# Channel sums of three convolution norms through one accumulated tile, and the gate product in four column strips

**Profiler page.** The page is one execution under the profiler, slowest core; times in us unless marked ns, Lnnn a source line. Parts: engine busy times, 40 slices in busy tenths (PEclk is TensorE's granted clock), DMA queues, the critical chain, the costliest instruction groups (busy, mean ns, idle before and its releaser), DMA issues.

```text
span 3248.0 us, 41139 instructions
## 1 busy us (share of the span) xinstructions
PE 3139.9 (97%) x14592; PEld 2528.6 (78%) x14592; DVE 1657.2 (51%) x3410; ACT 368.9 (11%) x899; POOL 77.8 (2%) x128
## 2 busy tenths in 40 slices
PE   8999999899888999989999999999999999999998
PEld 7788877788545886668888888888888888888876
DVE  7799232354556433136545544544454545455556
ACT  3000021111443002021000000000000000000013
POOL 0000000100012000000000000000000000000001
PEclk9999999999999999999999999999999999999999
DMA  7122223331118422631222321232232213213212
GB/s 229 53 77 67 79 66 105 118 122 48 52 30 284 156 79 95 226 123 66 90 65 72 107 81 58 84 104 77 65 92 89 90 52 103 83 55 108 86 49 94
DMA packets 299056, 306.92 MB, mean 94 GB/s; under 512 B 12680, under 2 KB 281612, under 8 KB 297023
## 3 DMA queue, kind: packets, MB, share of 16 engines
q1 hardware_dynamic: 293562, 280.38, 27.4%
q0 software_dynamic: 5376, 24.98, 2.2%
HBM read 291.36 MB, written 23.14 MB: 97 GB/s over the span
## 4 chain that ended last, share of the span: by engine, by line
PE 76%; DVE 2%; ACT 1%; issue 1%; DMA 0%; POOLq 0%; POOL 0%; DVEq 0%; SPq 0%; ACTq 0%
PE ps L956 58%; PE ps L1282 5%; PE ps L920 2%; PE ps L1646 2%; PE ps L925 2%; PE ps L1512 2%; PE ps L1321 1%; PE ps L1309 0%; PE ps L1310 0%; PE ps L1625 0%; ACT xT_region_b L1930 0%; PE ps L1251 0%; ACT xT_region_b L1748 0%; PE ps L1365 0%; PE ps L1563 0%
## 5 line engine op out<-in xcount | busy, mean ns | idle before, releaser
L956 PE MATMUL ps<-xT_region_b,weight_ring 128*128 128x272 f32 x2080 | 490.9, 392 | 1.1 <-DVE weight_ring L2186 1.1
L956 PEld LDWEIGHTS ps<-xT_region_b,weight_ring 128*128 128x128 f32 x2080 | 395.1, 190 | 82.9 <-issue 1.5
L956 PE MATMUL ps<-region_c,weight_ring 128*128 128x272 f32 x1664 | 401.4, 392 | 0.0
L956 PEld LDWEIGHTS ps<-region_c,weight_ring 128*128 128x128 f32 x1664 | 315.7, 190 | 65.3 <-issue 0.6
L925 PE MATMUL ps<-xT_region_b,weight_ring 128*128 128x272 f32 x1536 | 353.6, 393 | 2.7 <-DVE region_c L2154 1.1
L925 PEld LDWEIGHTS ps<-xT_region_b,weight_ring 128*128 128x128 f32 x1536 | 291.3, 190 | 63.6 <-issue 3.9
L956 PE MATMUL ps<-region_f 128*128 128x272 f32 x1408 | 336.9, 392 | 0.0
L956 PEld LDWEIGHTS ps<-region_f 128*128 128x128 f32 x1408 | 267.5, 190 | 55.1
L956 PE MATMUL ps<-region_f,weight_ring 128*128 128x272 f32 x960 | 229.9, 392 | 0.0
L1760 ACT ACTIVATE ext<-ps 128x272 f32<-128x272 f32 x100 | 39.7, 397 | 1625.9 <-PE ps L956 1614.0
L956 PEld LDWEIGHTS ps<-region_f,weight_ring 128*128 128x128 f32 x960 | 182.3, 190 | 37.7 <-issue 0.2
(11 more groups left out here) (393 smaller groups left out, 3609.9 us busy)
## 6 DMA issues: line engine op xcount, KB each, us to landing
weight_ring<-in_w_ffn_gate SPq DMA_DIRECT2D x44, 1024.0 KB, 5.0
weight_ring<-in_w_ffn_up SPq DMA_DIRECT2D x44, 1024.0 KB, 5.0
weight_ring<-in_w_in SPq DMA_DIRECT2D x36, 1024.0 KB, 5.2
weight_ring<-in_w_ffn_down SPq DMA_DIRECT2D x64, 512.0 KB, 4.1
weight_ring<-in_w_out SPq DMA_DIRECT2D x16, 1024.0 KB, 5.3
weight_ring<-in_w_ffn_down SPq DMA_DIRECT2D x32, 384.0 KB, 3.7
region_f<-in_cache_k_cmp SPq DMA_DIRECT2D x64, 128.0 KB, 2.0
region_f<-in_cache_v_cmp SPq DMA_DIRECT2D x64, 128.0 KB, 2.0
```

Of the source, the lines that this page charges most:

```text
L956: mm = pe.matmul(prod(k, r), lhs[:, t, :], rhs[:, t, :], start=(t == 0), stop=(t == m - 1))
```

**Old kernel.**

| what | value |
|---|---|
| median of three runs | 3250.27 us |
| the profiled execution | 3249.63 us |
| its span in the trace | 3248.0 us |
| TensorE busy | 3139.9 us (97%) |
| VectorE busy | 1657.2 us (51%) |
| ScalarE busy | 368.9 us (11%) |
| GpSimd busy | 77.8 us (2%) |
| chain that ended last, TensorE's share | 76% |

**Computes.**

```python
h = rmsnorm(x, norm_mix_g)
q, kc, vc, ks, vs, kw, vw, g, glu = jnp.split(h @ w_in, ...)      # 2048 -> 24 columns for g
gates = jax.nn.sigmoid(g + b_gate)
a, gate = jnp.split(glu, 2, axis=-1)
u = a * jax.nn.sigmoid(gate)
y = causal_dwconv(concat(prev, u), conv_w, conv_b)                # 1024 channels, width 31
mu = mean(y); var = mean(square(y - mu))                          # layernorm over 1024 channels
y = silu((y - mu) * rsqrt(var + EPS) * ln_g + ln_b)
o_conv = rmsnorm(y, grp_norm_conv_g)                              # mean of squares over 1024 channels
```

**Change tried.** For `lnmu`, GpSimd adds up the eight tiles of the convolution's output into `ACC`. For `lnvar` and `gconv`, ScalarE squares the tiles and VectorE adds them up, between its `input_first` and `input_middle` of the pair in question. TensorE then multiplies `ACC` once with ones, two products in place of sixteen for each norm. The `gconv` sum and its root move ahead of the group's transposes, which move behind product 4. The gate product accumulates four sets of four channel tiles into four strips of 32 partitions of one PSUM bank, ScalarE copies the four strips into `GPART`, and a product with the constant `gsum` adds them; this one stands in the middle of the first slab of `glu_group(1)`, which is taken out of the loop.

```diff
+    parts["gsum"] = q[:, None] % 32 == np.arange(GATES)[None, :]
...
-            def norm_sum(name, src=None, at=0):
-                _, base, n = NRM[name]
-                for kt in range(n):
...
-                    for h in range(2):
-                        mm = pe.matmul(PS[:, at + h, 0:HALF], ONES[:, :], t[:, h * HALF:(h + 1) * HALF],
-                                       start=(kt == 0), stop=(kt == n - 1))
-                    mm.then_inc(s_ss, 1)
+            def norm_sum(name):
+                pe.wait_ge(s_xad, ADDED[name])
+                for h in range(2):
+                    mm = pe.matmul(PS[:, 6 + h, 0:HALF], ONES[:, :], ACC[:, h * HALF:(h + 1) * HALF], start=True, stop=True)
+                mm.then_inc(s_ss, 1)
...
-                for kt in range(KT):
+                for m in range(4):
                     for h in range(2):
-                        mm = pe.matmul(PS[0:GATES, 2 + h, 0:HALF], WG[:, kt, :], HTL[:, kt, h * HALF:(h + 1) * HALF],
-                                       start=(kt == 0), stop=(kt == KT - 1))
+                        for j in range(4):
+                            mm = pe.matmul(PS[32 * j:32 * j + GATES, 2 + h, 0:HALF], WG[:, 4 * m + j, :],
+                                           HTL[:, 4 * m + j, h * HALF:(h + 1) * HALF], start=(m == 0), stop=(m == 3))
+                mm.then_inc(s_gm, 1)
+
+            def gate_sum():
+                pe.wait_ge(s_gs, 1)
+                for h in range(2):
+                    mm = pe.matmul(PS[0:GATES, 2 + h, 0:HALF], cst("gsum"), GPART[:, h * HALF:(h + 1) * HALF], start=True, stop=True)
                 mm.then_inc(s_gm, 1)
...
                     if j == 1:
-                        pe.wait_ge(s_gs, 1)
+                        pe.wait_ge(s_gs, 2)
...
+                    if type(i) is int and j == 0:
+                        for kt in range(KT):
+                            if kt == KT // 2:
+                                gate_sum()
...
                 if g == 2:
-                    norm_sum("lnvar", at=6)
+                    norm_sum("lnvar")
+                if g == 3:
+                    norm_sum("gconv")
+
+            def rows_beside(g):
+                if g == 3:
+                    pe.wait_ge(s_rt, 3)
                 if g >= 3:
                     for tt in range(5):
...
-                if g == 3:
-                    turned(pe, jobs["kvtok"] + 5)
-                    norm_sum("gconv", at=6)
...
                 input_product(q, 4, QWS[0], QTS[0])
+                if k == 0:
+                    rows_beside(g)
...
+            for j in range(4):
+                ins = act.activation(halves(GPART[32 * j:32 * j + GATES, :]), PS[32 * j:32 * j + GATES, 2:4, 0:HALF], ACT.Copy)
+            ins.then_inc(s_gs, 1)
+            act.wait_ge(s_gm, 2)
...
+            def squares_added(name, which):
+                before = ADDED[name] - (CT - 1)
+                for kt in range(1, CT):
+                    dve.wait_ge(s_sq, which * CT + kt + 1)
+                    dve.wait_ge(s_xad, before + kt - 1)
+                    dve.tensor_tensor(ACC, ACC, SQ[kt % 2], ALU.add).then_inc(s_xad, 1)
...
             input_first(2)
+            squares_added("lnvar", 0)
             input_middle(2)
...
             input_first(4)
+            squares_added("gconv", 1)
             input_middle(4)
...
+            for kt in range(1, CT):
+                pool.wait_ge(s_cv, kt + 1)
...
+                pool.tensor_tensor(ACC, ACC if kt > 1 else MIX[:, CT, :], MIX[:, CT + kt, :], ALU.add).then_inc(s_xad, 1)
```

More of the change, by code:

```diff
@@ L355, in hybrid_step @@
         SQ = [EX[:, k, 0:TOK] for k in range(2)]
+        ACC = flat(RC, 14 * TOK, TOK)
+        GPART = flat(RC, 15 * TOK, TOK)
+        ADDED = {"lnmu": KT - 1 + CT - 1, "lnvar": KT - 1 + 2 * (CT - 1), "gconv": KT - 1 + 3 * (CT - 1)}
         def bank(k):
@@ L1094, in glu_group @@
                     if j == 1:
-                        pe.wait_ge(s_gs, 1)
+                        pe.wait_ge(s_gs, 2)
                     w = RING[:, j, 0:KT * P].rearrange("p (t n) -> p t n", t=KT)
+                    if type(i) is int and j == 0:
+                        for kt in range(KT):
+                            if kt == KT // 2:
+                                gate_sum()
+                            for h in range(2):
+                                mm = pe.matmul(PS[:, h, 0:HALF], w[:, kt, :], HTL[:, kt, h * HALF:(h + 1) * HALF],
+                                               start=(kt == 0), stop=(kt == KT - 1))
+                        mm.then_inc(s_used[0], 1)
+                        continue
                     tile(j, KT, lambda kt: w[:, kt, :], hrhs(HTL)).then_inc(s_used[j], 1)
             first_group()
-            with pe.Fori(1, 4) as i:
+            glu_group(1)
+            with pe.Fori(2, 4) as i:
                 glu_group(i)
@@ L1138, in beside_qkv @@
                     turned(pe, end_of("gsmp"))
-                    norm_sum("lnmu", lambda kt: MIX[:, CT + kt, :], at=6)
+                    norm_sum("lnmu")
                 if g == 2:
-                    norm_sum("lnvar", at=6)
+                    norm_sum("lnvar")
[4 more added lines that the diff above has]
+                    pe.wait_ge(s_rt, 3)
                 if g >= 3:
@@ L1232, in _ @@
             pe.wait_ge(s_ps[3], PGR["out"])
-            beside_qkv(5)
+            rows_beside(5)
             def second_layer(p_):
@@ L1760, in first_product, with squares @@
                 act.activation(X1, prod(k, 0), ACT.Copy).then_inc(s_part, 1)
-            def squares(name, src, ready, pair=0):
-                _, base, n = NRM[name]
-                for kt in range(n):
+            def squares(name, which, src, ready):
+                before = ADDED[name] - (CT - 1)
+                for kt in range(CT):
                     ready(kt)
[L1767 to L1773, removed]
+                    if kt >= 3:
+                        act.wait_ge(s_xad, before + kt - 2)
+                    act.activation(SQ[kt % 2] if kt else ACC, src(kt), ACT.Square).then_inc(s_sq, 1)
+                act.wait_ge(s_ss, which)
+                act.wait_ge(s_rs, ROOTS[name])
+                act.activation(halves(SG[:, :]), PAIR[3], ACT.Sqrt, bias=cst("eps"), scale=1.0 / CCH).then_inc(s_rt, 1)
             def late_squares(which, ready):
@@ L1811, in _ @@
             act.wait_ge(s_gm, 1)
+            act.wait_ge(s_ones, 2)
+            for j in range(4):
+                ins = act.activation(halves(GPART[32 * j:32 * j + GATES, :]), PS[32 * j:32 * j + GATES, 2:4, 0:HALF], ACT.Copy)
+            ins.then_inc(s_gs, 1)
+            act.wait_ge(s_gm, 2)
             act.wait_ge(s_wg, 48)
@@ L1846, in _ @@
                         if g == 2 and k == 0:
-                            squares("lnvar", lambda kt: MIX[:, CT + kt, :], lambda kt: act.wait_ge(s_mu, kt + 1), pair=3)
+                            squares("lnvar", 2, lambda kt: MIX[:, CT + kt, :], lambda kt: act.wait_ge(s_mu, kt + 1))
                         if g == 2 and k == 1:
@@ L1852, in _ @@
                         if g == 3 and k == 0:
+                            squares("gconv", 3, lambda kt: MIX[:, CT + kt, :], lambda kt: act.wait_ge(s_y, kt + 1))
                             act.wait_ge(s_ust, 16 * (1 + NB))
                             turned_rows(0)
-                            squares("gconv", lambda kt: MIX[:, CT + kt, :], lambda kt: act.wait_ge(s_y, kt + 1), pair=3)
                     continue
@@ L2383, in _ @@
             input_weight_sums(1)
-            dve.wait_ge(s_ss, NRM["lnmu"][1] + CT)
+            dve.wait_ge(s_ss, 1)
             own.step(dve.tensor_scalar(halves(RS[:, :]), PAIR[3], 1.0 / CCH, None, ALU.mult))
@@ L3019, in _ @@
             pool.memset(ONES[:, :], 1.0).then_inc(s_ones, 1)
+            pool.memset(GPART, 0.0).then_inc(s_ones, 1)
             stores = [0]
@@ L3025, in store @@
                     stores[0] += 1
+            for kt in range(1, CT):
+                pool.wait_ge(s_cv, kt + 1)
+                if kt > 1:
+                    pool.wait_ge(s_xad, KT - 1 + kt - 1)
+                pool.tensor_tensor(ACC, ACC if kt > 1 else MIX[:, CT, :], MIX[:, CT + kt, :], ALU.add).then_inc(s_xad, 1)
             turned(pool, end_of("ucap"))
```

**Forecast.** TensorE was taken to bound the input projection. Norm sums 22.3, the group norm's wait 2.9 and the gate product 8.4, less 1.5 for new waits, gave 32.1 us less: 3218 us, range 3210 to 3231.

**After the run.** New time over old: 0.990, so faster.

The changed kernel takes 3216.9 us, the median of three runs (3216.05, 3216.89, 3221.73), against 3249.5 us before (the three runs named above and a fourth of 3248.80 us): a ratio of 0.990 (95% interval 0.9886 to 0.9914), 32.6 us less. A fourth run of it, disturbed throughout (granted clock 0.651, 4724 us), is left out of both.

What follows compares the result with a forecast made beforehand.

Steps and rivals of the forecast that it cites:

- TensorE paces this part, and what is taken from it comes off the end: Input projection: TensorE is busy almost without a gap, so time taken from it shortens the kernel unless a new wait appears.
- The norm sums give 22.3 us, and the wait at the group norm 2.9 us: Three norm sums: 25.2 us for 96 records becomes 2.9 us for twelve; the group norm's 2.89 us wait goes too.
- Four strips overlap; 5.5 us for the gate product and 0.9 us for the summing product, 8.4 us less: Gate product: 64 records fall from 14.8 us to 5.5 us at 0.07 to 0.10 each, plus 0.9 us summing product.
- The seven additions just fit, and I allow 1.5 us for what doesn't hide: VectorE's additions, some 5 us, fit between 407.9 and 414.5 us; strip copies have 3.7 us; 1.5 us allowed for both.
- Later stages move along as a whole: Stages after the changed part should start earlier as a whole, keeping the 32.1 us gain.

**Why the prediction was right.**

The forecast was 3218 us, and the measured time 3216.9 us. The main cause of the 32.6 us gained is that TensorE, which set the pace of the input projection, had less to do there and got no new wait: 42 products with the matrix of ones are gone (the three sums took 25.2 us and take 3.3 us), and 32 gate products run four at a time (14.8 and 3.9 us). With the norm sums alone the kernel became 22.9 us faster, with the gate part alone 9.3 us, which together is the gain.

That the forecast is only 1.1 us off is in part luck. In the traces the norm sums and the wait gave 24.9 us where 25.2 were forecast, the gate part 9.8 where 8.4 were, 1.5 us allowed for new waits were not needed, and 1.0 us was lost elsewhere: 33.6 us between the two spans, and 32.6 us between the medians.

*TensorE paces this part, and what is taken from it comes off the end.* Right. Neither half was swallowed by another engine. VectorE's convolution, 55 of 59 us busy in each group behind the gate product, could have held TensorE when it came 10 us earlier, but with the gate part alone TensorE didn't wait for it. VectorE had itself been waiting 14.5 us there before, and waits 4.7 us now.

*The norm sums give 22.3 us, and the wait at the group norm 2.9 us.* Right in sum: 6.4 + 6.9 + 11.6 = 24.9 us. One cost was not seen in it. Behind the wait of 2.9 us the granted clock of before was 0.62 and 0.53 for two stretches of 2 us, which made the sum there longer by about 1.7 us; part of the 9.58 us that was read as the price of 32 records was the price of the wait. With the sum put back behind the transposes this place took 12.7 us in place of 7.9 us, 4.8 us more, 1.7 us of them only by the clock: with the same wait filled with products that are thrown away it took 11.0 us.

*Four strips overlap; 5.5 us for the gate product and 0.9 us for the summing product, 8.4 us less.* Right in mechanism, the size too small: 3.9 us, 0.06 a record in place of the estimated 0.07 to 0.10, and 1.2 us for the summing product, 9.8 us less. The price of strips of 512 columns, scaled down with a margin, was the term that was off: its 0.13 us a record is busy time, and holds the latency at the end of each burst of eight records. Within a burst four records start every 0.46 us in the trace of before, which is 0.11 each, and 0.06 at 272 columns. With the order turned round, so that products that follow each other share a strip, the same 32 products took 12.2 us, 8.3 us longer (the kernel 11.7 us, with the rest elsewhere). The Trainium skill, in TensorEngine Tiling (Array Packing), section Theoretical Speedup, gives up to 4x where a dimension is at most 32; here 14.8 against 3.9 us is 3.8x, which agrees.

*The seven additions just fit, and I allow 1.5 us for what doesn't hide.* They fit: they end 1.1 us ahead of the sum, and no wait for them shows. The allowance was not needed for them, nor for the four strip copies: these were given 3.7 us as half a slab, but half a slab takes 7.5 us, and they end 2.6 us into it. How narrow this was shows when VectorE's additions stand behind its reads of products 2 and 3: TensorE waits 6.23 us at each of the two sums, its clock falls, and the two places lose 17.8 us, over half of the whole gain (the kernel lost 21.8 us).

*Later stages move along as a whole.* Nearly: in the profiled pair the lead of the changed kernel was 35.1 us behind the group norm and 33.6 us at the end, and moved between 33.1 and 37.0 us on the way. One place where it fell, from 37.0 to 35.3 us, can be pointed at. TensorE waits 2.23 us for the same VectorE result in both traces, but the first product behind it took 3.90 us before and 5.59 us after (the timeline of TensorE, before and then after):

```profile
1062.31 3.90 PE L956 MATMUL ps<-region_c,xT_region_b 128*128 128x272 f32 x16 [2.23 <-DVE region_c L2751]
```

```profile
1025.30 5.59 PE L953 MATMUL ps<-region_c,xT_region_b 128*128 128x272 f32 x16 [2.23 <-DVE region_c L2784]
```

The stretches of 2 us at these places (TensorE busy, records, granted clock, DMA), before and then after:

```profile
1062.00:1064.00 2.00, 1.69 (x8) 1.00 0.87 361
1064.00:1066.00 2.00, 2.00 (x10) 1.00 1.06 379
```

```profile
1025.00:1027.00 2.00, 1.70 (x6) 0.78 0.91 375
1027.00:1029.00 2.00, 2.00 (x6) 0.50 1.12 398
```

Behind the same wait the clock stayed at 1.00 once and was 0.50 the other time, 1.7 us apart. The spread of the three runs of the changed kernel fits this: the one of 3221.73 us had a mean granted clock of 0.987, the two near 3216 us 0.989, and 0.002 of 3220 us is some 6 us. Which places made the difference there isn't known, since only one run of each kernel has a trace.

**What to carry to other kernels.**

Where TensorE sets the pace, give the adding up of tiles ahead of a ones product to an engine with room, and put narrow products into different strips with neighbours in different strips; both came off the end in full here. Place the added chain by the moment at which its inputs are there and its sum is wanted: 5.7 us of additions cost nothing ahead of VectorE's reads of the next two products, and 9 us at each place behind them. And price a wait of TensorE with what follows it: behind an empty wait of 2.9 us the clock was 0.53 to 0.62 for 4 us in each of three traces, which cost 1.7 us more.

**What the runs showed of the hardware.**

- An empty wait of TensorE of 2.88 us was followed by granted clocks of 0.55 and 0.60 in two stretches of 2 us and cost 1.7 us on top of itself; one of 6.23 us cost 2.4 us on top (1.94 and 5.03 us for 0.92 and 3.66 us); the 2.88 us filled with 12 records of thrown-away products cost no clock. The two levels that the records show, full and half, are 2.4 and 1.2 GHz. Behind a wait of 2.23 us at the same place the clock was 1.00 in one trace and 0.50 in another, with the same work ahead of it; behind the short waits between transposes at the mean's sum it fell in four traces of eight. The Trainium skill, in TensorE: Matmul & The Clock Gate, section What's actually happening, says that the window over which the chip watches TensorE is free-running and isn't reset when the kernel starts. That agrees with the same wait falling to either side, though no run here shows the window itself.
- Float32 products of 24 output columns in four strips took 0.06 us a record of 272 columns, in one strip 0.23 us, and 0.19 us where the strip changed only every 16 records: there only the records around a change of strip ran side by side.
- The 64 weight loads of the strips kept up: they took 3.35 us from first to last, beside 3.87 us of products.
